# Gates of the first mixer in tiles, and GpSimd's decay tables placed between VectorE's key rows

**Profile.** The page is one execution under the profiler, slowest core; times in us unless marked ns, Lnnn a source line. Parts: engine busy times, 40 slices in busy tenths (PEclk is TensorE's granted clock), DMA queues, the critical chain, the costliest instruction groups (busy, mean ns, idle before and its releaser), DMA issues. The chain is left out here.

```text
span 1421.1 us, 16599 instructions
## 1 busy us (share of the span) xinstructions
PE 1234.5 (87%) x6560; PEld 936.4 (66%) x6560; DVE 1055.0 (74%) x1248; ACT 695.8 (49%) x901; POOL 338.0 (24%) x134
## 2 busy tenths in 40 slices
PE   4897995678999689999999859967996899999992
PEld 3676884547844668888888734435455788888881
DVE  4577896657545749999999757867256599999994
ACT  6222342131332247777777532248222577777770
POOL 2000000500000005554554200000000164666641
PEclk8899997889899589999999969979995899999996
DMA  9789446015331659999999192462016699999945
GB/s 320 250 279 318 131 155 230 15 45 207 123 119 45 254 211 369 394 373 373 373 381 370 52 352 90 137 238 101 10 43 258 217 374 381 371 386 390 388 184 193
DMA packets 63828, 337.52 MB, mean 238 GB/s; under 512 B 11933, under 2 KB 12446, under 8 KB 49668
## 3 DMA queue, kind: packets, MB, share of 16 engines
q1 hardware_dynamic: 52212, 313.68, 59.1%
q0 software_dynamic: 11392, 22.39, 4.5%
q10 hardware_dynamic: 144, 0.35, 0.1%
HBM read 324.92 MB, written 28.84 MB: 249 GB/s over the span
## 5 line engine op out<-in xcount | busy, mean ns | idle before, releaser
L1487 PE MATMUL ps<-ring_r,work_r 128*128 128x512 f32 x536 | 212.0, 395 | 0.0
L2546 DVE TENSOR_TENSOR ring_r<-ring,early_mod_r 128x2048 fp32r<-128x2048 f32 x76 | 184.5, 2457 | 27.9 <-ACT early_mod_r L1646 27.4
L869 POOL TENSOR_TENSOR work<-work,early_mod 128x1024 f32<-128x1024 f32 x30 | 160.5, 5349 | 145.7 <-ACT work L1646 145.7
L1485 PE MATMUL ps<-early_mod_r,work_r 128*128 128x512 f32 x468 | 187.8, 401 | 8.1 <-DVE work_r L2849 4.7
L1646 ACT ACTIVATE work<-ps 128x512 f32<-128x512 f32 (+3 forms) x121 | 80.3, 672 | 232.1 <-PE ps L1487 133.1
L1486 PE MATMUL ps<-early_mod_r,work_r 128*128 128x512 f32 x468 | 183.7, 393 | 0.0
L1646 ACT ACTIVATE work_r<-ring 128x2048 fp32r<-128x2048 f32 (+2 forms) x83 | 129.6, 1582 | 65.1 <-PE ps L995 65.1
L986 PE MATMUL ps<-const,work 128*128 128x128 f32 (+1 forms) x696 | 104.0, 293 | 51.2 <-ACT work L1646 24.9
L1646 ACT ACTIVATE early_mod_r<-ring 128x2048 fp32r<-128x2048 f32 x79 | 147.6, 1909 | 0.3 <-PE ps L1487 0.3
L1485 PE MATMUL ps<-work_r 128*128 128x512 f32 x324 | 131.9, 407 | 7.2 <-DVE work_r L2849 4.7
L986 PEld LDWEIGHTS ps<-const,work 128*128 128x128 f32 (+1 forms) x696 | 88.6, 151 | 73.1 <-issue 27.1
(11 more groups left out here) (326 smaller groups left out, 2317.7 us busy)
## 6 DMA issues: line engine op xcount, KB each, us to landing
ring<-in_moe_w_up_dram SPq DMA_DIRECT2D x33, 2048.0 KB, 10.1
early_mod<-in_ada_w_dram SPq DMA_DIRECT2D x80, 512.0 KB, 4.6
ring<-in_moe_w_gate_dram SPq DMA_DIRECT2D x19, 2048.0 KB, 9.2
hT<-in_moe_w_down_dram SPq DMA_DIRECT2D x16, 2048.0 KB, 9.1
ring<-in_moe_w_down_dram SPq DMA_DIRECT2D x15, 2048.0 KB, 9.6
work<-in_moe_w_gate_dram SPq DMA_DIRECT2D x14, 2048.0 KB, 9.9
ring<-in_ab_w_in_dram SPq DMA_DIRECT2D x6, 2048.0 KB, 9.9
ring<-in_ada_w_dram SPq DMA_DIRECT2D x8, 1024.0 KB, 14.9
```

Of the source, the lines that this page charges most:

```text
L869: return nc.gpsimd.tensor_tensor(yb[buf], yb[buf], mod[:, 5 * D:6 * D], ALU.mult)
L1485: mm(out, a_lo, w_hi, start=first_, stop=False)
L1487: return mm(out, a_hi, w_lo, start=False, stop=last_)
L2546: v.tensor_tensor(half_of(l, m, half, True), half_of(l, m, half), highs[(2 * m + half) % MHIGHS].bitcast(F32), ALU.subtract).then_inc(SV.s ...
```

**Old kernel.**

- median of 3 runs: 1424.84 us (1420.19 to 1428.41)
- the profiled execution: 1423.19 us, span 1421.1 us
- TensorE busy: 1234.5 us (87%)
- VectorE busy: 1055.0 us (74%)
- ScalarE busy: 695.8 us (49%)
- GpSimd busy: 338.0 us (24%)
- ScalarE idle before it empties `zb` (until 228.70 us): 20.09 us, ended by the DMA `sum_rows<-work`
- 222 to 231 us: TensorE busy, granted clock: 1.97 of 9 us, 0.73
- 231 to 241 us: the same: 3.63 of 10 us, 0.50
- 262 to 298 us: the same: 23.48 of 36 us, 0.86
- 305 to 335 us: the same: 29.02 of 30 us, 1.00

**Task.**

```python
mod = cond @ ada_w[layer] + ada_b[layer]
# gated linear attention, first half of the mixer of layer 0
gk = jax.nn.log_sigmoid(ga @ gla_w2 + gla_b) / GLA_GATE_TAU
b = jnp.cumsum(g, axis=-2)                 # inside chunks of 64
b_last = b[..., -1:, :]
q_dec = q * jnp.exp(b)
k_dec = k * jnp.exp(-b)
a = jnp.where(incl, q_dec @ k_dec.T, 0.0)
o_intra = a @ v
upd = (k * jnp.exp(b_last - b)).T @ v
state = exp(b_last) * state + upd          # chunk after chunk
o = o_intra + q_dec @ state
oa = rms_norm(o, gla_norm) * silu(za)
# gated delta rule, second half: decays from cumsum(g), triangular solve, a second scan
```

**Change tried.** The last side sum of the projection (number 5) goes to `gla_spare` instead of `pzb`, so that ScalarE's emptying of `zb` waits for one store less. TensorE no longer waits for the first barrier: it goes on to the logits, in banks 4 and 7. ScalarE loads its table of exponentials ahead of the barrier. Gates (VectorE), sums (TensorE) and exponentials (ScalarE) go tile by tile; tiles 2 and 3 are summed after the first scores. Zeroing of `kz`, `ku`, `at_g` and the product of `gla_gain` with `pz` move from VectorE to GpSimd. GpSimd's decay tables are issued in groups, each after the key rows of one tile. Of the sides, three of the seven between the first barrier and the loop stay there, and four move behind the second barrier, to the start of `gdn_inverses`.

```diff
--- before.py
+++ after.py
@@ -262,11 +262,11 @@
         conv_act = Steps(sem("conv_act"), ["silu", "sq"])
         conv_pe = Steps(sem("conv_pe"), ["ss"])
         init_dve = sem("init_dve")
-        gate_pool = sem("gdn_gate_pool")
-
-        GATE_PE = Steps(sem("gla_gate_pe"), ["small", "z", "cums"])
-        GATE_ACT = Steps(sem("gla_gate_act"), ["abs", "e", "l", "eb", "enb", "ekb"])
-        GATE_DVE = Steps(sem("gla_gate_dve"), ["small", "g", "zg"])
+        GATE_POOL = Steps(sem("gates_pool"), ["zeros", "gla", "gdn"])
+
+        GATE_PE = Steps(sem("gla_gate_pe"), ["small", "z0", "z1", "c0", "c1", "c2", "c3"])
+        GATE_ACT = Steps(sem("gla_gate_act"), ["a0", "a1", "e", "l", "x0", "x1", "x2", "x3"])
+        GATE_DVE = Steps(sem("gla_gate_dve"), ["small", "g0", "g1", "g2", "g3"])
         GLP_PE = Steps(sem("gla_prep_pe"), ["qkT", "A", "u0", "u1"])
         GLP_DVE = Steps(sem("gla_prep_dve"), ["qd", "kz", "ku"])
         GLA_PE = Steps(sem("gla_pe"), ["o", "int0", "int1"])
@@ -471,7 +471,7 @@
 
         SIDE = [(0, 2 + i) for i in range(4)] + [(1, i) for i in range(6)]
         SIDE_A = 6
-        per_step = {0: (0, 0, 0, 0), 1: (0, 0, 0, 0), 2: (2, 3, 3, 3), 3: (3, 3, 3, 3), 4: (1, 1, 1, 2), 5: (1, 1, 1, 2), 6: (1, 1, 1, 2), 7: (5, 5, 0, 0)}
+        per_step = {0: (0, 0, 0, 0), 1: (0, 0, 0, 0), 2: (2, 3, 3, 3), 3: (3, 3, 3, 3), 4: (1, 1, 1, 2), 5: (1, 1, 1, 2), 6: (1, 1, 1, 2), 7: (2, 4, 4, 0)}
         side_at, _u = [], 0
         for n in range(8):
             for c in per_step[n]:
@@ -499,6 +499,8 @@
 
             if SIDE_A <= i < SIDE_B:
                 return x.rearrange("p t d -> p (t d)")[:, 1024 * (i % 2):1024 * (i % 2) + 1024]
+            if i == SIDE_A - 1:
+                return gla_spare[:, 3072:4096]
             if i < SIDE_A:
                 return pzb.rearrange("p t f -> p (t f)")[:, 1024 * (i % 2):1024 * (i % 2) + 1024]
             return side_late[i % 2]
@@ -638,6 +640,7 @@
 
         O_BANK, INTER_BANK = 0, 1
         PAIR_BANKS = (("a", 4, 0), ("b", 5, 2))
+        Z_BANKS = (4, 7)
         GATE_BANK, UP_BANK, TURN_BANK, Y_BANK, X_BANK = 3, 0, 1, 4, 6
 
         def cols(t):
@@ -936,18 +939,31 @@
                 tt = nc.gpsimd.tensor_tensor
                 pool.wait_ge(early_in, 16)
                 pool.wait_ge(PRE_DVE.sem, PRE_DVE.at(0, "colj"))
-                pool.wait_ge(GATE_PE.sem, GATE_PE.at(0, "cums"))
+                pool.wait_ge(GATE_PE.sem, GATE_PE.at(0, "c3"))
+                pool.wait_ge(GLP_DVE.sem, GLP_DVE.at(0, "ku"))
                 tt(dec_g, each("tri_c"), by_token(g_b), ALU.mult).then_inc(S.sem, S.one("g"))
                 tt(rows1, each("ident_c"), by_token(lbk), ALU.mult).then_inc(S.sem, S.one("k"))
                 pool.wait_ge(S.sem, S.at(0, "k"))
                 tt(rows1, rows1, dec_g, ALU.add).then_inc(S.sem, S.one("w1"))
+                pool.wait_ge(GLP_DVE.sem, GLP_DVE.at(1, "ku"))
                 tt(cols1, each("strict_c"), by_token(colj), ALU.add).then_inc(S.sem, S.one("c1"))
                 tt(rows2, each("ident_c"), by_token(lq), ALU.mult).then_inc(S.sem, S.one("q"))
                 pool.wait_ge(S.sem, S.at(0, "q"))
                 tt(rows2, rows2, dec_g, ALU.add).then_inc(S.sem, S.one("w2"))
+                pool.wait_ge(GLP_DVE.sem, GLP_DVE.at(2, "ku"))
                 tt(cols2, each("incl_c"), by_token(colj), ALU.add).then_inc(S.sem, S.one("c2"))
+                pool.wait_ge(GLP_DVE.sem, GLP_DVE.at(3, "ku"))
                 z_ = pzb.rearrange("p t (a b) -> p (t a) b", a=HEADS)
-                tt(z_, z_, gdn_gain.unsqueeze(1).to_broadcast([P, NB, P]), ALU.mult).then_inc(gate_pool, 1)
+                tt(z_, z_, gdn_gain.unsqueeze(1).to_broadcast([P, NB, P]), ALU.mult).then_inc(GATE_POOL.sem, GATE_POOL.one("gdn"))
+
+            def gla_ready():
+
+                pool.wait_ge(phase_done, 3 * 1)
+                for z_ in (kz, ku, at_g):
+                    ins = nc.gpsimd.memset(z_, 0.0)
+                ins.then_inc(GATE_POOL.sem, GATE_POOL.one("zeros"))
+                nc.gpsimd.tensor_tensor(on_g.rearrange("p t a b -> p (t a) b"), pz.rearrange("p t (a b) -> p (t a) b", a=HEADS),
+                                        gla_gain.unsqueeze(1).to_broadcast([P, NB, P]), ALU.mult).then_inc(GATE_POOL.sem, GATE_POOL.one("gla"))
 
             nc.gpsimd.dma_start(first_cols.rearrange("p n k -> p (n k)"), a["first_cols"]).then_inc(first_cols_in, 16)
             pool.wait_ge(FIRST_DVE.sem, FIRST_DVE.at(0, "k41"))
@@ -965,6 +981,7 @@
             param(pos_i[:], a["pos_cols"])
             param(gain_col, a["gain_cols"])
             nc.gpsimd.memset(side_pad, 0.0).then_inc(pad_ready, 1)
+            gla_ready()
             gdn_decays()
             pool.wait_ge(phase_done, 3 * 2)
             nc.gpsimd.dma_start(gain2, bc(a["norm_ffn"][0])).then_inc(gains_in, 16)
@@ -1099,28 +1116,27 @@
                 pe.wait_ge(PRE_DVE.sem, PRE_DVE.at(0, "g"))
                 gf = g_b.rearrange("p t h -> p (t h)")
                 for n, m in enumerate((cst("tri"), cst("later"), cst("in_chunk", 0, P), cst("in_chunk", P, P))):
-                    ins = mm(bank(1)[:, 16 * n:16 * n + 16], m, gf, start=True, stop=True)
+                    ins = mm(bank(5)[:, 16 * n:16 * n + 16], m, gf, start=True, stop=True)
                 ins.then_inc(PRE_PE.sem, PRE_PE.one("cum"))
 
-            def gla_gates():
-                for t in range(TT):
-                    o = 256 * (t % 2)
-                    ins = mm(bank(2 + t // 2)[:, o:o + 256], smallT[0:SMALL + 1, cols(t)], w2aug[0:SMALL + 1, :], start=True, stop=True)
-                ins.then_inc(GATE_PE.sem, GATE_PE.one("z"))
-                pe.wait_ge(GATE_DVE.sem, GATE_DVE.at(0, "g"))
-                for t in range(TT):
-                    g = gate_g[:, 256 * t:256 * t + 256]
-                    for f in range(2):
-                        mm(bank(4 + t)[:, cols(f)], g[:, cols(f)], cst("tri"), start=True, stop=True)
-                    ins = mm(bank(4 + t)[:, 256:512], cst("later"), g, start=True, stop=True)
-                ins.then_inc(GATE_PE.sem, GATE_PE.one("cums"))
-                gdn_pre()
+            def gla_logits():
+                for half in range(2):
+                    for t in (2 * half, 2 * half + 1):
+                        o = 256 * (t % 2)
+                        ins = mm(bank(Z_BANKS[half])[:, o:o + 256], smallT[0:SMALL + 1, cols(t)], w2aug[0:SMALL + 1, :], start=True, stop=True)
+                    ins.then_inc(GATE_PE.sem, GATE_PE.one(f"z{half}"))
+
+            def gla_sums(t):
+                pe.wait_ge(*emptier(28 + t))
+                pe.wait_ge(GATE_DVE.sem, GATE_DVE.at(0, f"g{t}"))
+                g = gate_g[:, 256 * t:256 * t + 256]
+                for f in range(2):
+                    mm(bank(t)[:, cols(f)], g[:, cols(f)], cst("tri"), start=True, stop=True)
+                mm(bank(t)[:, 256:512], cst("later"), g, start=True, stop=True).then_inc(GATE_PE.sem, GATE_PE.one(f"c{t}"))
 
             def gla_turn(t):
                 if t:
                     pe.wait_ge(GLP_DVE.sem, GLP_DVE.at(t - 1, "kz"))
-                else:
-                    pe.wait_ge(GATE_ACT.sem, GATE_ACT.at(0, "ekb"))
                 for n in range(4):
                     ins = turn(bank(6)[:, cols(n)], pqk[:, t, cols(n)])
                 ins.then_inc(GLP_PE.sem, GLP_PE.one("qkT"))
@@ -1143,13 +1159,19 @@
 
             def gla():
 
-                gla_gates()
                 gla_turn(0)
+                gla_sums(0)
+                gla_sums(1)
+                gdn_pre()
                 gla_scores(0)
+                gla_sums(2)
+                gla_sums(3)
+                pe.wait_ge(PRE_DVE.sem, PRE_DVE.at(0, "colj"))
                 gla_updates(0)
                 for t in range(TT):
                     if t + 1 < TT:
                         gla_turn(t + 1)
+                    pe.wait_ge(GATE_ACT.sem, GATE_ACT.at(0, f"x{t}"))
                     pe.wait_ge(GLA_DVE.sem, GLA_DVE.at(t, "A"))
                     for hd in range(HEADS):
                         ins = mm(bank(t)[:, cols(hd)], at_g[:, hd], pv[:, t, cols(hd)], start=(hd == 0), stop=False,
@@ -1599,7 +1621,7 @@
             norm()
             project_ab()
             nc.tensor.drain().then_inc(phase_done, 1)
-            pe.wait_ge(phase_done, 3 * 1)
+            gla_logits()
             gla()
             nc.tensor.drain().then_inc(phase_done, 1)
             pe.wait_ge(phase_done, 3 * 2)
@@ -1795,7 +1817,7 @@
                                     elif kind == "za":
                                         ins = f(pz[:, t], src, ACT.Silu)
                                     elif kind == "zb":
-                                        act.wait_ge(side_out, 16 * SIDE_A)
+                                        act.wait_ge(side_out, 16 * (SIDE_A - 1))
                                         ins = f(pzb[:, t], src, ACT.Silu)
                                     else:
```

(57 more changed lines are left out.)

**After the run.** New time over old: 0.9856, so faster.

The changed kernel takes 1405.38 us (median of 4 runs, 1401.68 to 1406.84) against 1423.80 us for the kernel before (median of 4, 1420.19 to 1428.41): ratio 0.9856, 95% interval 0.9829 to 0.9882. The profiled execution took 1404.90 us, its span is 1402.7 us, 18.4 us less than before.

The account below looks back on a forecast made before the run. The prediction held the kernel bound there by a chain across engines, neither DMA nor a busy engine. Terms: 17.5 - 2 + 4.5 - 2.5 = 17.5 us, less 2 us for GpSimd, giving 1409.5 us, range 1402 to 1418.

Parts of the forecast that it names:

- The barrier: First barrier: without ScalarE's wait for the last side sum's store it falls about 5 us earlier, near 226 us.
- The tables between the key rows: Loop over tiles: with GpSimd's tables between the key rows, 4.5 us go, on the path.
- From the barrier to the first queries: Old order takes 21.7 us; earlier gates and tile-by-tile work, with the earlier barrier, bring queries some 17.5 us earlier.
- the gates start at 231.5 us: Behind the first barrier: ScalarE's part, about 6 us with one table load out, gives gates at about 231.5 us.
- 2 us aside for GpSimd: Taken off the sum: GpSimd's zeroing and gain product may hold up small operations of VectorE, 2 us.
- from the gates to the first queries: One tile's gate, sum and exponentials, a quarter or so of 11.7 us, end near 235 us.
- Sums ahead of the first update: Loop over tiles: sums of tiles 2 and 3 stand ahead of the first update and give back about 2 us.
- The sides ahead of the inverses: Behind the second barrier: four sides precede the inverses' first product, the fourth awaits its DMA; products 2 to 3 us late.

**Why the prediction was right, and where its steps missed.**

It was foretold that the change makes the kernel 15 us faster, 1409.5 us in a range of 1402 to 1418 us. The measured time is 1405.4 us, 18.4 us faster by the medians and by the profiled spans.

The main cause is that waits went out of one chain across ScalarE, VectorE, TensorE and GpSimd between the end of the projection and the end of the first mixer's loop over tiles, where no engine was busy enough to set the time. From VectorE's last instruction of the projection to the end of that loop it was 72.29 us before and 55.20 us after, 17.1 of the 18.4 us. The second barrier, behind the first mixer, falls 17.7 us sooner (287.54 instead of 305.25 us), and the rest of the kernel keeps it: from there to the end 1115.9 us before, 1115.2 us after.

**The barrier, foretold 5 us: right.** ScalarE had waited for the store of the last side sum before it could empty its tiles, and everyone waited for ScalarE. VectorE's wait there fell from 5.40 to 0.31 us. With that one wait put back the kernel took 1411.6 us, and it was 60.52 us from VectorE's last instruction of the projection to the end of the loop, 5.3 us longer than in the changed kernel.

**The tables between the key rows, foretold 4.5 us: right, a little low.** In these traces a VectorE instruction with two inputs in SBUF does not run beside a GpSimd instruction that reads there; it waits until that one is over. Before, the pair of key rows of tile 1 took 5.41 us beside GpSimd's 4.68 us product and that of tile 3 0.85 us with GpSimd idle. From the first state update to the end of the loop the trace gives 34.67 us before and 29.66 us after, 5.0 us less. The state updates, with one of their two tensors in PSUM, took 1.43 us for four in the kernel before, both beside a GpSimd product (at 263.06 us) and without one (at 283.96 us). With GpSimd's waits between its tables taken out of the changed kernel, the loop took 5.75 us more. With nothing but these waits added to the kernel before, the loop took 7.7 us less, and the run was 0.38% faster (0.07 to 0.69%). The Trainium skill, "SBUF — State Buffer", section "Who interferes with whom", says that a VectorE instruction with two SBUF inputs contends with a GpSimd instruction that reads SBUF, not with one that only writes it, and that one in a two-port mode, which a copy can enter, contends with GpSimd too. The traces agree on the first: a two-input instruction of 0.19 us kept its time beside GpSimd's zeroing in the changed kernel, and took 4.54 us beside its product where GpSimd's waits between the tables were taken out. A copy of 0.17 us took 0.85 to 2.21 us beside the zeroing, as the second would have it; no trace shows in which mode it ran.

**From the barrier to the first queries, foretold 12.5 us less besides the 5 us of the barrier: too much.** Measured were 21.66 us before and 14.41 us after, 7.3 us less, and the queries came 12.9 us earlier on the trace's axis instead of 17.5 us. The step that failed is the one that let the gates start at 231.5 us, when ScalarE's logarithms end. The logarithms did end then (231.2 us), but the gates started at 235.84 us, 10.63 us after the barrier against 9.92 us before: the earlier logits gained nothing on the way to the gates (0.7 us more), and the gain stands between gates and queries (8.0 us less). The price of the three sides left ahead of them was missing from the sum: the first waited 2.93 us for its DMA, then 2.0 us for GpSimd's gain product, as its 3.30 us against 1.28 us show. With the three sides moved into the loop the gates started 6.13 instead of 10.63 us after the barrier, when the logarithms ended (the loop then gave 2.4 us back, as the sides met GpSimd's tables there); with only the gain product moved behind the tables they started after 8.82 us and the side took 1.28 us. The prediction had set 2 us aside for GpSimd, and for small instructions; it was of that size, and hit a side.

**Inside that term, from the gates to the first queries, foretold about 3.5 us: right, a little low.** It was 11.74 us before and 3.78 us after. With TensorE's sums of all tiles made before the first exponentials it was 8.07 us, so that order gives 4.3 us there; but the loop gave 3.0 us back, because the first update then had no sums ahead of it, and about 1.3 us remain. The other 3.7 us of the 8.0 were not taken one by one; the traces place them in gates made tile by tile (the first sum 0.58 instead of 1.28 us behind the first gate) and in first queries that need only their own tile's exponentials, with no side ahead of them (1.16 instead of 4.47 us behind the last sum). VectorE's zeroing and gain product had ended 2.3 us before the exponentials in the kernel before (248.6 and 250.9 us), so moving them to GpSimd took nothing off that path.

**Sums ahead of the first update, foretold 2 us lost: 0.3 us on balance.** The first queries came 12.9 us earlier and the first state update 12.6 us earlier. The sums did cost time there, as the 3.0 us above show, but the prediction did not name a gain in the same place: the key rows of tile 0 had taken 3.39 us beside GpSimd's tables and took 0.85 us after.

**The sides ahead of the inverses, foretold 2 to 3 us lost: nothing lost.** VectorE's first product there came 6.84 instead of 4.77 us after the barrier, as foretold, 1.06 us of it a wait for the fourth side's DMA. TensorE ran other products meanwhile and waited only 0.75 us for VectorE (0 before). Its next products, the first level of the inverses, had waited 0.67 us for ScalarE before and for nothing after, so that they began 11.90 us after the barrier in both kernels (317.15 - 305.25 and 299.44 - 287.54; timelines of TensorE, before and after):

```profile
314.41 2.08 PE L1186 MATMUL ps<-early_mod,work 64*64 64x64 f32 x64
317.15 2.08 PE L1186 MATMUL ps<-ring 64*64 64x64 f32 x64 [0.67 <-ACT ring L1646]
```

```profile
297.52 2.08 PE L1208 MATMUL ps<-early_mod,work 64*64 64x64 f32 x64 [0.75 <-DVE work L2456]
299.44 2.08 PE L1208 MATMUL ps<-ring 64*64 64x64 f32 x64
```

The total was near in part by luck, because misses offset each other: 4.6 us too much before the queries, against 1.7 us at the first update, 0.5 us at the key rows, 2.5 us at the inverses and the 2 us set aside for GpSimd. They leave 2.1 us more than the 15.5 us of the forecast's sum, 17.6 us, where 17.7 were measured at the second barrier.

**What to carry to other kernels.**

Work handed from VectorE to GpSimd is not out of VectorE's way: in these traces an instruction of VectorE with two SBUF inputs stands still until the whole GpSimd instruction that reads there is over (5.31 us for a side of 1.28 us), so place GpSimd's long ones in the stretches where VectorE has PSUM inputs or waits, and look for single instructions that take far more than their twins. When a stage is made shorter, price each instruction that still stands ahead of its first step on the same engine, with the DMA that feeds it; what is ready first does not set the start. And a late instruction costs nothing while the engine that needs it has other work or another wait that lasts as long: compare when the consumer starts, not when the producer ends.

**What the runs showed of the hardware.**

Where they exclude each other, GpSimd and VectorE take turns by whole instructions, not by time: in the kernel before one key row got in between two of GpSimd's tables after 0.90 us and the next waited 2.48 us for the one behind (timelines of VectorE and GpSimd).

```profile
253.71 0.90 DVE L2370 SCALAR_TENSOR_TENSOR work<-work,ring 64x256 f32<-64x256 f32 x1
...
254.41 2.41 POOL L943 TENSOR_TENSOR hT<-hT,ring 128x1024 f32<-128x1024 f32 x1
...
254.63 2.48 DVE L2370 SCALAR_TENSOR_TENSOR work<-work,ring 64x256 f32<-64x256 f32 x1
```

It also goes the other way: GpSimd's table that met a side took 2.87 us, its twin of the same shape 1.90 us.

The granted clock moves times of some microseconds in stretches that no edit touches. The stretch from the end of the inverses to the end of the second mixer's scan took 47.9 and 48.2 us at 0.90 in the kernels before and after, 52.5 us at 0.82 with all sums made before the first exponentials, and 53.4 us at 0.78 in the kernel before with only GpSimd's tables held back. And in the first mixer TensorE idled 10.86 us ahead of the sums in the changed kernel, which then ran at 0.50 and 0.55, and 8.41 us with the gain product late, where the clock was 1.00 from 240 to 245 us; the loop was 2.5 us shorter. The idle time alone does not settle it: with all sums made first TensorE had idled 11.50 us, longer than in the changed kernel, and yet a pair of its 128x256 products took 0.60 instead of 1.06 us already 5.7 us after the sums began, in the changed kernel 9.3 us after. Why the clock stood where it did was not tried. It means that in this kernel a gain of 1 or 2 us on the path can be read in a trace and not in the times.
